# A two-layer hybrid backbone: layer 1's PSUM banks are dealt anew, its attention rows are turned by DMA, and the program is ordered anew

### What does this kernel compute?

```python
def token_mixer(h, hc, w_in, ...):
    q, k, v, cv, cgt, sb, scg, su = jnp.split(h @ w_in, SPLITS, axis=-1)
    ...
    q = apply_rope(heads(q, N_Q_HEADS), cos, sin)
    k = apply_rope(heads(k, N_KV_HEADS), cos, sin)
    a = latent_window_attention(q, k, heads(v, N_KV_HEADS), kc, vc, sink)
    cf = conformer_conv(cv, cgt, w_conf_dw, b_conf_dw, conf_ln_g, conf_ln_b)
    s = short_conv(sb, scg, su, w_sc_dw)
    y = merge_groups(a, cf, s, g_group, w_out)

def conformer_conv(val, gate, w_dw, b_dw, ln_g, ln_b):
    u = val * jax.nn.sigmoid(gate)
    u = dwconv(u, w_dw) + b_dw
    return jax.nn.silu(layer_norm(u, ln_g, ln_b))

def merge_groups(a, cf, s, g_group, w_out):
    ga, gc, gs = jnp.split(g_group, [ATTN_W, ATTN_W + CONF_W])
    z = jnp.concatenate([rms_norm(a, ga), rms_norm(cf, gc), rms_norm(s, gs)], axis=-1)
    return z @ w_out
```

### What was edited?

For layer 1 alone (`laid` and `four`):

- Scores take banks 0, 1, 6 and 7 in turn instead of 0, 1 and 7.
- Convolution, LayerNorm sums and group-norm sums take banks 2 and 3 in turn instead of bank 6; the output matmuls go on using 2 and 3.
- The attention's rows are turned from ZA into ZT by one DMA transpose for each 128 tokens (16 in all, 128x512 elements each, issued by SyncE). The transposes on TensorE (`ztr`) and the two copies out of PSUM (`zev` on VectorE, `zea` on ScalarE) are gone. An output matmul waits for its own 128 tokens alone.

For both layers: the RANKS numbers are others, so the instructions of each engine may stand in another order.

```diff
-SHARE = {"u_out": 0.1, "u_in": 0.1, "xt": 0.05, "x_in": 0.5, "x_out": 0.5}
+SHARE = {"u_out": 0.1, "u_in": 0.1, "xt": 0.05, "zt": 0.05, "x_in": 0.5, "x_out": 0.5}
...
-RANKS = [{"ht": -0.032, "rope": -0.27, "conf norm": 0.072, "values": -0.067, "exps": 0.232,
-          "residual": 1.045, "norm": -0.02, "finish": -0.163, "tail ht": 0.04, "transposes": -0.271,
-          "scores": -0.082, "conf": 0.094, "short": 0.223, "tail": -0.094, "late": -0.492, "next": -0.19,
-          "up": 0.263, "gated": 0.376, "win": -1.289, "premix": 0.074, "rope ld": 2.106},
-         {"ht": -1.415, "rope": -0.16, "conf norm": 0.006, "values": -0.109, "exps": -0.039,
-          "residual": 0.53, "norm": 0.021, "finish": -0.103, "tail ht": -0.067, "transposes": 0.78,
-          "scores": -0.205, "conf": 0.146, "short": 0.159, "tail": -0.192, "late": -1.085, "next": -5.269,
-          "up": 0.337, "gated": 0.386, "win": -16.666, "premix": -0.919, "rope ld": -0.991}]
+RANKS = [{"ht": -0.042, "rope": -0.303, "conf norm": 0.037, "values": -0.068, "exps": 0.234,
+          "residual": 1.083, "norm": -0.024, "finish": -0.163, "tail ht": 0.049, "transposes": -0.271,
+          "scores": -0.084, "conf": 0.095, "short": 0.205, "tail": -0.094, "late": -0.515, "next": -0.177,
+          "up": 0.327, "gated": 0.087, "win": -1.351, "premix": 0.01, "rope ld": -1.71},
+         {"ht": -0.679, "rope": -0.431, "conf norm": 0.011, "values": -0.086, "exps": 1.222,
+          "residual": 2.165, "norm": 0.075, "finish": -0.267, "tail ht": 2.459, "transposes": 0.481,
+          "scores": -0.298, "conf": -0.088, "short": -0.118, "tail": -0.307, "late": -1.665, "next": -2.693,
+          "up": -0.293, "gated": 0.53, "win": -0.09, "premix": 5.857, "rope ld": -0.053}]
...
+def laid(l):
+
+    return l in (1,)
+
+
+def four(l):
+
+    return l in (1,)
...
+    def norm_bank(l):
+        return (2, 3)[turns("nb", 2)] if four(l) else 6
+
     def conf(l, nT):
         for T in range(nT):
             N = tgeom(T)[1]
             for cc in range(2):
-                yield "PE", [hold("ps", 6), hold("tmp", cc), ("ucp", l, T), ("cw", l, cc)]
-                f_free = take("ps", 6, "cvb", l, T, cc)
+                f = norm_bank(l)
+                yield "PE", [hold("ps", f), hold("tmp", cc), ("ucp", l, T), ("cw", l, cc)]
+                f_free = take("ps", f, "cvb", l, T, cc)
                 t_free = take("tmp", cc, "zc", l, T, 4 + cc)
-                step("conv", ("PE", pe(8 * N) + 0.15, ("conv", l, T, cc)), l=l, T=T, cc=cc, f_free=f_free)
+                step("conv", ("PE", pe(8 * N) + 0.15, ("conv", l, T, cc)), l=l, T=T, cc=cc, f=f, f_free=f_free)
                 yield "ACT", [("conv", l, T, cc)]
-                step("cvb", ("ACT", act(N, 0.11), ("cvb", l, T, cc)), l=l, T=T, cc=cc, t_free=t_free)
+                step("cvb", ("ACT", act(N, 0.11), ("cvb", l, T, cc)), l=l, T=T, cc=cc, f=f, t_free=t_free)
             spawn(conf_norm(l, T), RANKS[l]["conf norm"])
 
...
-        yield "PE", [("hb", l, T, 1), hold("ps", 6)]
-        step("mean", ("PE", pe(2 * N), ("mean", l, T)), l=l, T=T, hb=hb, f_free=take("ps", 6, "mu", l, T))
+        f = norm_bank(l)
+        yield "PE", [("hb", l, T, 1), hold("ps", f)]
+        step("mean", ("PE", pe(2 * N), ("mean", l, T)), l=l, T=T, hb=hb, f=f, f_free=take("ps", f, "mu", l, T))
         yield "DVE", [("mean", l, T), hold("tmp", 2)]
-        step("mu", ("DVE", dve(N), ("mu", l, T)), l=l, T=T, tm_free=take("tmp", 2, "zc", l, T, 5))
+        step("mu", ("DVE", dve(N), ("mu", l, T)), l=l, T=T, f=f, tm_free=take("tmp", 2, "zc", l, T, 5))
...
-        yield "PE", [("csq", l, T, 1), hold("ps", 6)]
-        step("var", ("PE", pe(2 * N), ("var", l, T)), l=l, T=T, hb=hb, f_free=take("ps", 6, "ln", l, T, "ln"))
+        f = norm_bank(l)
+        yield "PE", [("csq", l, T, 1), hold("ps", f)]
+        step("var", ("PE", pe(2 * N), ("var", l, T)), l=l, T=T, hb=hb, f=f, f_free=take("ps", f, "ln", l, T, "ln"))
         yield "ACT", [("var", l, T)]
-        step("cln", ("ACT", act(N, 0.093), ("ln", l, T, "ln")), l=l, T=T)
+        step("cln", ("ACT", act(N, 0.093), ("ln", l, T, "ln")), l=l, T=T, f=f)
...
-        yield from gnorm(l, T, 4, 2, 6, 2)
+        yield from gnorm(l, T, 4, 2, norm_bank(l), 2)
...
-            yield from gnorm(l, T, 6, 2, 6, 2)
+            yield from gnorm(l, T, 6, 2, norm_bank(l), 2)
...
-                    bk = [(0, 1, 7)[turns("score", 3)] for _ in range(2)]
+                    bk = [(0, 1, 6, 7)[turns("score4", 4)] if four(l) else (0, 1, 7)[turns("score", 3)] for _ in range(2)]
...
-        yield "DVE", [("rec", l, T, c), ("ztr", l, T - 2, 1) if T >= 2 else None]
+        yield "DVE", [("rec", l, T, c)] + (za_read(l, T - 2) if T >= 2 else [])
         step("av", ("DVE", dve(N), ("av", l, T, c)), l=l, T=T, c=c)
+
+    def za_read(l, T):
+        return [("zt%d" % t, l, T) for t in range(tgeom(T)[1] // 128)] if laid(l) else [("ztr", l, T, 1)]
...
+            if laid(l):
+                yield "SP", [("zsc", l, T, t), z_free(l, T)]
+                step("zt", ("SP", 0.1, ("zt%d" % t, l, T), 0.5), l=l, T=T, t=t, z_free=z_free(l, T))
+        if laid(l):
+            return
...
-                yield "PE", [hold("ps", 2), ("wout", l), ("zev", l, T), ("zea", l, T), ("zn", l, T, 5), ("zn", l, T, 7), ("placed",) + gid + (i,)]
+                yield "PE", [hold("ps", 2), ("wout", l)] + ([("zt%d" % t, l, T)] if laid(l) else [("zev", l, T), ("zea", l, T)]) + [("zn", l, T, 5), ("zn", l, T, 7), ("placed",) + gid + (i,)]
...
-                w.wait_ge(*after("zev", l, T))
-                w.wait_ge(*after("zea", l, T))
+                if laid(l):
+                    w.wait_ge(*after("zt%d" % t, l, T))
+                else:
+                    w.wait_ge(*after("zev", l, T))
+                    w.wait_ge(*after("zea", l, T))
...
-            def mu(l, T, tm_free):
+            def mu(l, T, f, tm_free):
                 N = tgeom(T)[1]
                 free(tm_free)
                 w.wait_ge(*after("mean", l, T))
-                ts(TMP[2][:, 0:N], psf[6][:, 0:N], 1.0 / 256, ALU.mult).then_inc(*mark("mu", l, T))
+                ts(TMP[2][:, 0:N], psf[f][:, 0:N], 1.0 / 256, ALU.mult).then_inc(*mark("mu", l, T))
...
-                if T >= 2:
+                if T >= 2 and laid(l):
+                    for t in range(tgeom(T - 2)[1] // 128):
+                        w.wait_ge(*after("zt%d" % t, l, T - 2))
+                elif T >= 2:
                     w.wait_ge(*after("ztr", l, T - 2, 1))
...
+            def zt(l, T, t, z_free):
+                if z_free is not None:
+                    w.wait_ge(*after(*z_free))
+                w.wait_ge(*after("zsc", l, T, t))
+                sp.dma_start_transpose(out=ZT[T % 2][:, 0:4, t * 128:(t + 1) * 128], in_=ZA[T % 2][:, t, :]).then_inc(*landed("zt%d" % t, l, T))
```

More of the change, by code:

```diff
@@ L1236, in rot, with conv @@
                 mm(psf[f][:, 0:N], PERM[:, 0:128], TN[tb][:, 0:N], True, True).then_inc(*mark("rot", n))
-            def conv(l, T, cc, f_free):
+            def conv(l, T, cc, f, f_free):
                 N = tgeom(T)[1]
@@ L1244, in conv @@
                     for g in range(4):
-                        i = mm(psf[6][32 * g:32 * g + 32, 0:N], CW[:, (4 * cc + g) * 8 + j, :], UP[:, 4 * cc + g, 4 * j:4 * j + N], j == 0, j == 7)
+                        i = mm(psf[f][32 * g:32 * g + 32, 0:N], CW[:, (4 * cc + g) * 8 + j, :], UP[:, 4 * cc + g, 4 * j:4 * j + N], j == 0, j == 7)
                 i.then_inc(*mark("conv", l, T, cc))
@@ L1249, in ones, with mean @@
                 return mm(out[:, 0:N], ONESB[:, 0:128], src[:, 0:N], start, stop)
-            def mean(l, T, hb, f_free):
+            def mean(l, T, hb, f, f_free):
                 N = tgeom(T)[1]
@@ L1255, in mean, with var @@
                 for cc in range(2):
-                    i = ones(psf[6], N, TMPB[hb[cc]], cc == 0, cc == 1)
+                    i = ones(psf[f], N, TMPB[hb[cc]], cc == 0, cc == 1)
                 i.then_inc(*mark("mean", l, T))
-            def var(l, T, hb, f_free):
+            def var(l, T, hb, f, f_free):
                 N = tgeom(T)[1]
@@ L1419, in v_copy, with cvb @@
                 run(VT[:, i0:i0 + N // 128, :, 0:64], psf[f][:, 0:N].rearrange("p (i h e) -> p i h e", h=2, e=64), AF.Copy).then_inc(*mark("v", l, g))
-            def cvb(l, T, cc, t_free):
+            def cvb(l, T, cc, f, t_free):
                 N = tgeom(T)[1]
@@ L1424, in cvb @@
                 w.wait_ge(*after("conv", l, T, cc))
-                run(TMP[cc][:, 0:N], psf[6][:, 0:N], AF.Identity, bias=col(l, 40 + cc)).then_inc(*mark("cvb", l, T, cc))
+                run(TMP[cc][:, 0:N], psf[f][:, 0:N], AF.Identity, bias=col(l, 40 + cc)).then_inc(*mark("cvb", l, T, cc))
             def csq(l, T, cc, hb):
@@ L1433, in log, with cln @@
                 run(out[:, 0:N], src[:, 0:N], AF.Ln, scale=1.0 / width, bias=EPSC[:, 0:1]).then_inc(*mark("ln", *key))
-            def cln(l, T):
+            def cln(l, T, f):
```

(4 more changed lines are left out.)

### What does the profiler show before the change?

One profiled execution on the slowest core, in us unless ns is written; L12 is line 12 of the kernel. 1 busy time (PEld: TensorE's weight loads), 2 busy tenths in 40 slices (PEclk: granted clock), 3 DMA queues, 4 the chain that ended last, 5 costly groups with the idle time before them and its releaser, 6 DMA issues.

```text
span 1794.7 us, 34946 instructions; the slowest of 8 cores (1777.4 to 1794.7 us)
## 1 busy us (share of the span) xinstructions
PE 1629.6 (91%) x11424; PEld 872.2 (49%) x11424; DVE 1137.6 (63%) x2240; ACT 908.4 (51%) x1694; POOL 629.8 (35%) x633
## 2 busy tenths in 40 slices
PE   1799898777999999899999999988689999999997
PEld 1455444444555544456554445444345554445543
DVE  1543456676889853598954435568879885168831
ACT  2432577677665532355532326788755552145521
POOL 2141203343544433333333232134444433334332
PEclk9899999797999999999999999999899999999999
DMA  9789557587486634433424635555449652345512
GB/s 190 181 150 160 132 107 166 116 184 164 118 175 108 116 67 142 111 62 69 71 65 135 153 69 130 95 116 141 129 124 189 112 100 71 118 109 91 83 48 82
DMA packets 99824, 213.22 MB, mean 119 GB/s; under 512 B 43328, under 2 KB 55232, under 8 KB 98112
## 3 DMA queue, kind: packets, MB, share of 16 engines
q0 software_dynamic: 27072, 103.96, 35.0%
q1 hardware_dynamic: 72576, 107.03, 20.0%
HBM read 268.03 MB, written 37.97 MB: 170 GB/s over the span
## 4 chain that ended last, share of the span: by engine, by line
PE 64%; DVE 13%; issue 8%; DMA 6%; ACT 6%; POOL 2%; DVEq 0%; POOLq 0%; ACTq 0%; SPq 0%
PE psf L1187 63%; DVE BIG L1526 8%; ACT BIG L1366 3%; DMA BIG<-wada 3%; DMA XT<-x 2%; ACT TMP L1366 1%; DVE TMP L1526 1%; DMA BIG<-win 1%; POOL STAT L1790 1%; PE psf L1209 1%; ACT XN L1366 1%; DVE BIG L1518 1%; DMA BIG<-u 1%; DVE BIG L1773 1%; POOL XT L1864 1%
## 5 line engine op out<-in xcount | busy, mean ns | idle before, releaser
L1187 PE MATMUL psf<-HT,BIG 128*128 128x386 bf16 (+5 forms) x4960 | 901.9, 341 | 14.7 <-DVE BIG L1526 6.6
L1187 PEld LDWEIGHTS psf<-HT,BIG 128*128 128x128 bf16 x4960 | 481.7, 98 | 402.3 <-issue 26.4
L1187 PE MATMUL psf<-BIG 128*128 128x512 bf16 (+6 forms) x4392 | 617.9, 322 | 45.7 <-ACT BIG L1366 23.7
L1526 DVE SCALAR_TENSOR_TENSOR BIG<-psf,VEC,BIG 128x448 f32<-128x448 f32 (+4 forms) x968 | 582.2, 626 | 64.6 <-ACT BIG L1366 26.8
L1187 PEld LDWEIGHTS psf<-BIG 128*128 128x128 bf16 (+2 forms) x4392 | 287.8, 99 | 364.1 <-issue 120.8
L1366 ACT ACTIVATE BIG<-psf,VEC 128x384 f32<-128x384 f32 (+2 forms) x484 | 283.9, 588 | 275.3 <-PE psf L1187 274.2
L1366 ACT ACTIVATE TMP<-psf 128x512 f32<-128x512 f32 (+1 forms) x164 | 96.5, 591 | 361.4 <-PE psf L1187 350.8
L1888 POOL TENSOR_TENSOR BIG<-BIG 128x1152 bf16<-128x1152 bf16 (+1 forms) x88 | 197.8, 2248 | 155.6 <-DVE BIG L1526 155.6
L1366 ACT ACTIVATE BIG<-psf 128x512 bf16<-128x512 f32 (+3 forms) x371 | 203.2, 593 | 69.7 <-PE psf L1187 65.9
L1790 POOL TENSOR_TENSOR STAT<-STAT,NHALF 128x1 f32<-128x1 f32 x138 | 83.8, 611 | 394.1 <-DVE STAT L1523 393.8
L1864 POOL TENSOR_TENSOR XT<-XT,TMP 128x512 f32<-128x512 f32 x136 | 175.3, 1307 | 65.4 <-DVE TMP L1526 65.2
(11 more groups left out here) (85 smaller groups left out, 950.6 us busy)
## 6 DMA issues: line engine op xcount, KB each, us to landing
BIG<-wup POOLq DMA_DIRECT2D x88, 512.0 KB, 5.7
xs_scratch<-XT SPq DMA_DIRECT2D x52, 512.0 KB, 2.8
XT<-xs_scratch SPq DMA_DIRECT2D x51, 512.0 KB, 4.1
BIG<-wada POOLq DMA_DIRECT2D x40, 512.0 KB, 7.8
XT<-x SPq DMA_DIRECT2D x32, 512.0 KB, 8.4
BIG<-win POOLq DMA_DIRECT2D x28, 512.0 KB, 6.7
BIG<-wdn POOLq DMA_DIRECT2D x22, 512.0 KB, 5.8
BIG<-u SPq DMA_DIRECT2D x32, 270.0 KB, 6.6
```

What stands on the lines that cost most here:

```text
L1187: return pe.matmul(out, lhsT, rhs, start=start, stop=stop, skip_group_check=True)
L1526: return dve.scalar_tensor_tensor(out=out, in0=in0, scalar=s, in1=in1, op0=op0, op1=op1)
```

### How fast was the old version?

| | |
|---|---|
| time, median of 3 runs | 1972.62 us (1801.79 to 2018.38) |
| time of the profiled execution | 1796.26 us |
| its span, slowest core | 1794.7 us |
| spans of the 8 cores | 1777.4 to 1794.7 us |
| granted TensorE clock of the cores | 0.967 to 0.973 |
| TensorE busy | 1629.6 us (91%) |
| VectorE busy | 1137.6 us (63%) |
| ScalarE busy | 908.4 us (51%) |
| GpSimd busy | 629.8 us (35%) |

### What was predicted before the run?

Layer 1's mixer was taken as a chain between engines: 5 us of transposes, 3 of copies and 3 of exponentials, less 2 for landings and 3 for shared banks, took 1796 to 1790 us; 8 times in 10 between 1774 and 1812 us.

### Faster or slower?

Slower: a run takes 1.4% more time than it did.

| | before | changed |
|---|---|---|
| time, median | 1801.79 us | 1823.54 us |
| ratio to before, undisturbed executions | | 1.0141 (95%: 1.0115 to 1.0166) |
| time of the profiled execution | 1796.26 us | 1822.72 us |
| its span, slowest core | 1794.7 us | 1821.2 us |
| spans of the 8 cores | 1777.4 to 1794.7 us | 1810.4 to 1821.2 us |

The change makes the kernel 1.4% slower, about 25 us. TensorE and VectorE are busy for less time than before, so what was added is idle time (117 of the changed kernel's 11360 matmuls, a per cent, left no record, so its 1623.1 us may be a little low). The medians are of five runs each, and the ratio leaves out the executions in which a die was slowed.

A forecast was written before the change was run, and what follows sets the result against it.

The forecast's parts named there:

- What bounds the mixer: Layer 1's mixer, 1160 to 1300 us: a chain between engines, none its bound; TensorE idle for 30.2 us of 140.
- The cost of the shared banks, 3 us: Layer 1: convolution and norms take the output matmuls' two banks in turns with them, charged at 3 us.
- The strongest way to the other side: Layer 1: norm matmuls wait behind 16 output tiles holding both banks, 2 us each, 32 us: 1822 us; slower by over 2%: 0.07.
- The DMA transposes: Layer 1's attention rows: removed transposes save perhaps 5 of 7 us, copies 3 us; landings cost 2 us, about 3 us each.
- The gain of 6 us net: Layer 1's attention rows: 5 us of transposes and 3 us of copies saved, less 2 us for landings.
- The fourth score bank, 3 us: Layer 1's scores run one pack further ahead of the exponentials, saving 3 of 12.6 us of waits on ScalarE.
- The new order, "small pieces either way": Both layers: the changed instruction order moves small pieces either way, with no size in the sum.

### Why was the prediction wrong?

**The main cause of the outcome.** In layer 1, convolution, LayerNorm sums and group sums now share two PSUM banks with the output matmuls. A column tile of 512 tokens has four output tiles of 128 tokens, and each holds both banks until VectorE has read it (the read is called `post` here). With that, a column tile's LayerNorm variance sum stands on TensorE behind all four output tiles of the column tile before, and the rest of its norm chain, 22 us from the last `post` to the next output matmul, is no longer hidden. Column tiles come 56.9, 51.9 and 54.9 us apart instead of 42.8, 43.6 and 46.3, 31 us more in all. Three runs bear on it:

- With the DMA transposes in place and the old rank numbers, dealing layer 1's banks anew and nothing else took the kernel from 1815.3 to 1880.9 us, and the gaps between column tiles (from the `post` of the last output tile of one to that of the first of the next) from 51.1 to 94.7 us in all.
- With the variance sum put behind the four output tiles in the kernel before, its banks untouched, the time rose by 2.4% (1845.4 us).
- With the variance sum put early in the changed kernel, its banks still shared, the time did not fall (1832.1 us beside 1823.5): output tiles waited longer for the banks. So the cost is that of the shared banks, and the late variance sum is the form that it takes in this order.

Whether the fourth score bank has a part in the 3.6% of the first of these runs was not separated.

**The forecast as a whole.** It was 1790 us in a range of 1774 to 1812 us; 1823.5 us lie above it.

**What bounds the mixer.** The prediction read it as a chain between engines, with no engine full. That held: TensorE's busy time fell from 1629.6 to 1623.1 us and the time rose. But then the prediction summed removed busy time and waits, as if each stood on the chain. For a chain the question is which step a change puts behind which other, and that can't be read from busy sums.

**The cost of the shared banks, 3 us.** This is the step that failed. It was set as a small charge without going through which matmul takes bank 2 or 3 after which. In its place the column tiles came 31 us further apart in the changed kernel, and with the order left at the old rank numbers the new deal of the banks, the fourth score bank included, cost 65.6 us between the medians (58.5 us counted from the end of layer 0). The diff has what is needed: for each column tile eight output halves hold these banks until `post` has read them, and the two convolutions, mean, variance and group sums have to be fitted in between. Bank 6 was not a spare; it was what let norms and output tiles run side by side.

**The strongest way to the other side.** It named 1822 us, by norm matmuls that stand behind the output tiles' banks: the right mechanism and, by chance, nearly the right time. It was priced at 2 us for each of 16 output tiles. Measured, it comes once for each column tile: the gaps between column tiles are 32.0, 30.0 and 31.1 us in place of 13.8, 14.2 and 19.8, while the four tiles within got closer together (70.5 us in place of 84.8 over the three column tiles). At 1822 us it is 1.4% over 1796 us, so it was no case of over 2%, and yet it lay outside the stated range: the prediction named the outcome and gave it too little weight.

**The DMA transposes.** The prediction charged 2 us for their landings and credited 8 us for the transposes and copies that went. The landings were right: 16 transposes landed in 2.5 us (median; the estimate was 3), and no wait of TensorE ends with them. The gain of 6 us net failed: with the transposes by DMA and nothing else changed the kernel took 0.6% more (1815.3 us). On the shared banks they win: with the transposes put back on TensorE the changed kernel took 1849.5 us, 1.3% more by the ratios to the kernel before, but only 7.2 us (0.4%) more from the end of layer 0 on. The latter is the safer size: both kernels issue the same steps in layer 0, and there the granted clock was 0.93 to 0.94 in one trace and 0.96 to 0.97 in the other. The transposes and their copies had taken the shared banks too, and that is the likely reason, but it isn't shown: of the waits ahead of the transposes only 1.6 us ended with `post`.

**The fourth score bank, 3 us.** No gain can be seen: TensorE's waits that end with ScalarE's writes into BIG rose from 12.6 to 25.4 us. Alone it wasn't measured.

**The new order, "small pieces either way".** For the time up to layer 1's first output tile it holds between the two kernels, 1179.9 and 1181.3 us. Elsewhere it is off. With the old rank numbers the changed kernel took 1880.9 us, so the new ones are worth 3.0% on the new banks by the ratios, and 38 us (2.1%) counted from the end of layer 0. With them 12.0 us of TensorE's work moved from behind the last output tile to ahead of it: the changed kernel is 36.9 us slower from its first output tile to its last, and 11.8 us faster behind that.

**The clock.** It wasn't in the sum. With more idle time in the mixer, TensorE's granted clock from 1170 to 1350 us fell from 0.93 to 0.85 (the two levels are 1.2 and 2.4 GHz), as the windows of both traces show:

```profile
1170.00:1350.00 180.00, 145.88 (x1207) 74.36 (x1206) 143.54 (x274) 132.06 (x277) 78.17 (x74) 0.93 0.52 129
```

```profile
1170.00:1350.00 180.00, 128.67 (x1084) 63.52 (x1100) 108.02 (x229) 123.28 (x254) 56.71 (x56) 0.85 0.47 115
```

The first is before, the second changed. The lower clock comes with less busy time of TensorE, 128.7 us in place of 145.9 in these 180 us; how much of the loss it makes was not separated. The Trainium skill, "TensorE: Matmul & The Clock Gate", in its section "A second HAM failure mode: psum-queue depth-cycling", describes frequent short idle times between matmul groups that make the clock go up and down between its two levels. The traces fit that in so far as the stretch with more idle time has the lower clock, 0.85 against 0.93; no run here varies the idle time alone.

### What carries over to other kernels?

Before a PSUM bank is given from one use to another, list for each bank every step that takes it and the step that gives it back, in the order in which TensorE will issue them. A bank is worth the overlap of two chains, not the busy time of its users: here bank 6 let most of a 22 us norm chain run beside four output tiles, for each column tile. When a transpose is moved off TensorE, look at whose PSUM banks it leaves as well as at its time.

The Trainium skill, "PSUM — Partial Sum Buffer", in its section on bank collisions, says to guard PSUM with semaphores by bank and group of 32 partitions, or more simply by bank, and not by address. This kernel guards it by bank, with `hold` and `take`. TensorE's waits for `post`, which gives the banks free, went from 2.7 us in five to 11.1 us in ten when two chains met at one pair of banks.

### What did the runs show that had not been expected?

- Turning the attention's rows by DMA, without 64 TensorE transposes and their copies, made the kernel before 0.6% slower, and the same step made the kernel with shared banks 0.4% to 1.3% faster.
- Priorities of the host-side scheduler belong to one layout: old numbers on the new layout cost 2.1% to 3.0%, at the same instructions.
- In the kernel before, the place of three small sums (two matmuls of some 0.3 us each for a column tile) in TensorE's order moved the time by 2.4%.
- An order can move work out of a later stage into the waits of an earlier one: 12 us of up projections did, and so the loss up to the last output tile (38.3 us) is larger than the loss in the span (26.5 us).
